# Fused encoder layer on eight cores: in the last token-block pair GpSimd's row addition goes behind the second block's root, and its store goes out on ACT's queue

## The chip, the cores and the metric

The kernel runs on all 8 cores of one Trainium2 chip, each core taking one sequence of the batch of 8. The metric is the device time in microseconds (us) of the slowest core. An engine is named as the profile names it: PE (TensorE), DVE (VectorE), ACT (ScalarE), POOL (GpSimd), SP (SyncE, which here only issues DMAs). DVEq, ACTq, POOLq and SPq are these engines' sequencers.

## The reference

A core computes one layer for its 2048 tokens of 1024 channels. A mixing sublayer (convolution, windowed attention, memory attention, gated merge) is followed by the channel sublayer. Only the end of the channel sublayer matters here:

```python
def layer_norm(x, g, b):
    xf = x.astype(jnp.float32)
    mu = jnp.mean(xf, axis=-1, keepdims=True)
    var = jnp.mean(jnp.square(xf - mu), axis=-1, keepdims=True)
    return ((xf - mu) * lax.rsqrt(var + LN_EPS)).astype(x.dtype) * g + b
...
    gate, up = jnp.split(x @ w_ffn_in, 2, axis=-1)
    ffn = (jax.nn.silu(gate) * up) @ w_ffn_out
    return layer_norm(DEEPNORM_ALPHA * x + ffn, ln2_g, ln2_b)
```

Each token's row of the output is therefore: sum, mean and variance over 1024 channels, subtract the mean and multiply by g, multiply by the reciprocal root, add b.

## The kernel before, in words

The 2048 tokens are 16 blocks of 128 (`tb` = 0 to 15), a block being one tile of 128 partitions (tokens) by 1024 float32 (channels), 512 KB. The mixing sublayer, the first layer norm and the two products of the channel sublayer follow one another, each engine's instructions in an order written out by hand. Blocks 0 to 9 of the last product are done one at a time by `f2_block`, blocks 10 to 15 in three pairs by `f2_pair`, which forms two blocks from seven half products instead of eight.

`f2_pair(14, ...)` is the last call (`last` is true), and what follows it is the end of the program. `Xa` is block 14 and `Xb` block 15. `acc` (L1516, DVE) adds a product from PSUM to a half of a block, `square` (L1521, ACT) sums the squares of a half, and `stats(t)` makes mean and variance with four DVE instructions of one element per partition (L1531, L1534, L1537, L1540) and then the root with `ln_rstd` (L1212, POOL, a power of -0.5). A block's last steps are:

- `ln_center` (L1216, DVE): subtract the mean, multiply by g
- `ln_scale` (L1220, DVE): multiply by the root, add b
- a DMA to `out` (L152, the helper `dma`, with the engine that issues it as its first argument)

For block 14 `ln_scale` isn't used. Its multiplication by the root is done by ACT (L1611) and the addition of b by POOL (L1613), which the texts below call the row addition, and SP issues the store of 512 KB. The reason is that DVE is occupied with block 15's sums at that time. Block 15 is finished behind `f2_pair` by `pair_rows(15, 2)`: two L1216 of 512 channels each, then two L1220 of 512 channels, each followed by a store of 256 KB on SP. The program ends when SP has seen the three semaphores of the `out` stores (L1779 in the kernel before).

An engine runs its instructions in program order. A token given to `run` or `dma` is a wait on another engine's semaphore. In the kernel before the row addition stands ahead of block 15's root in POOL's order:

```python
t_row = pool.run(lambda: nc.gpsimd.tensor_tensor(out=Xa, in0=Xa, in1=ln2t[1], op=ALU.add), [t_row])
dma(sp, out_d[tb * 128:(tb + 1) * 128, :], Xa, s_out[tb % 3], [t_row])
```

Of the kernel before, what the change touches and what calls it, by code (L numbers as in the profile page):

```python
# [8 lines left out]
ALU = mybir.AluOpType  # L9
# [93 lines left out]
def _build(plan):  # L103
    nc = bass.Bass("TRN2", target_bir_lowering=False)
# [26 lines left out]
    out_d = nc.dram_tensor("out", [T, D], F32, kind="ExternalOutput").ap()  # L131
# [6 lines left out]
    act = Eng(nc, nc.scalar, "act", plan)  # L138
    dve = Eng(nc, nc.vector, "dve", plan)
    pool = Eng(nc, nc.gpsimd, "pool", plan)  # L140
    sp = Eng(nc, nc.sync, "sp", plan)
# [4 lines left out]
    def new_slot(name="s"):  # L146
        _slot_n[0] += 1
        return Slot(nc, f"{name}{_slot_n[0]}")

    def dma(e, out, in_, slot, deps=()):  # L150
        e.wait(deps)
        e.eng.dma_start(out=out, in_=in_).then_inc(slot.sem, 16)  # L152
        slot.count += 16
        return slot.tok()
# [140 lines left out]
    def load_xt(k):  # L295
# [8 lines left out]
        out=ident_f[:], in_=ident_f[:], pattern=[[-1, 128]], compare_op=ALU.not_equal,  # L304
# [5 lines left out]
    for i, (bs, cm) in enumerate(((2, -1), (-3, 1))):  # L310
        t_msk = [pool.run(lambda: nc.gpsimd.affine_select(
            out=msk[:, i, :], in_=msk[:, i, :], pattern=[[0, 128]], compare_op=ALU.is_ge, fill=0.0, base=bs,
# [15 lines left out]
    for r in range(4):  # L328
        t_id4 = dve.run(lambda: nc.vector.tensor_scalar(
            out=ident4[32 * r:32 * r + 32, :], in0=ident_f[32 * r:32 * r + 32, 32 * r:32 * r + 32],  # L330
            scalar1=0.5, scalar2=None, op0=ALU.mult), [t_identf])
    t_bg = dve.run(lambda: nc.vector.tensor_scalar(
        out=bgate[:], in0=bgate[:], scalar1=0.5, scalar2=None, op0=ALU.mult), [t_small])
    t_cvec = dve.run(lambda: nc.vector.tensor_scalar(
        out=cvec[:, 4:12], in0=cvec[:, 4:12], scalar1=0.5, scalar2=None, op0=ALU.mult), [t_small])
# [755 lines left out]
    ln2t = [ln1t[:, i, :] for i in range(2)]  # L1091
# [119 lines left out]
    def ln_rstd(t3, k, out):  # L1211
        return pool.run(lambda: nc.gpsimd.tensor_tensor(  # L1212
            out=out, in0=mvt[:, k % 4, 1:2], in1=eps_t[:, 2:3], op=ALU.pow), [t3, t_eps])
# [82 lines left out]
    s_out = [new_slot("out") for _ in range(3)]  # L1296
# [178 lines left out]
    def forms(name):  # L1475
        return [t for k, t in t_form.items() if k[0] == name]
# [22 lines left out]
    def f2_pair(tb, fill, counts):  # L1499
        last = tb == 14  # L1500
# [4 lines left out]
        Xa, Xb = HB[tb], HB[tb + 1]  # L1505
# [4 lines left out]
        def product(bk, A, B, first, deps):  # L1510
            for j in range(11):
                tk = mm(ps[:, bk, :], A(j), B(j), first and j == 0, j == 10, deps if j == 0 else (), inc=(j == 10), onto=not first)
            return tk

        def acc(X, cols, bk, deps, scalar=ALPHA, total=None):
            return dve.run(lambda: nc.vector.scalar_tensor_tensor(  # L1516
                out=X[:, cols], in0=X[:, cols], scalar=scalar, in1=ps[:, bk, :], op0=ALU.mult, op1=ALU.add,
                accum_out=total), deps)
# [5 lines left out]
        def filler(i):  # L1524
            for _ in range(counts[i]):
                if fill:
                    fill.pop(0)()

        def stats(t):
            st, mv = stt[:, t % 4, :], mvt[:, t % 4, :]  # L1530
            t3 = dve.run(lambda: nc.vector.tensor_scalar(  # L1531
                out=mv[:, 0:1], in0=sm[t][0], scalar1=sm[t][1], scalar2=1.0 / D, op0=ALU.add, op1=ALU.mult), [h[t]])
            pair_tok["mean", t] = t3
            t4 = dve.run(lambda: nc.vector.scalar_tensor_tensor(  # L1534
                out=mv[:, 1:2], in0=mv[:, 0:1], scalar=mv[:, 0:1], in1=eps_t[:, 0:1],
                op0=ALU.mult, op1=ALU.subtract), [t3, t_eps])
            t5 = dve.run(lambda: nc.vector.tensor_scalar(  # L1537
                out=st[:, 3:4], in0=st[:, 1:2], scalar1=st[:, 2:3], scalar2=1.0 / D, op0=ALU.add, op1=ALU.mult),
                [sq[t, 0], sq[t, 1]])
            t6 = dve.run(lambda: nc.vector.tensor_tensor(out=mv[:, 1:2], in0=st[:, 3:4], in1=mv[:, 1:2], op=ALU.subtract), [t4, t5])  # L1540
            pair_tok["rs", t] = ln_rstd(t6, t, rs16[:, 16 + t:17 + t])
            pair_tok["sq", t] = [sq[t, 0], sq[t, 1]]
# [35 lines left out]
        def p7():  # L1578
            t = product(x, lambda j: actT[j][:, b], lambda j: T3[:, j], False, [r6, forms("T3"), sa["3"]])
            t = acc(Xb, H, x, [t, r5], 1.0, sm[tb + 1][1])  # L1580
            h[tb + 1] = [t]
            square(tb + 1, 1, Xb, H, t)
            return t

        def p3():
            t = product(z, lambda j: S[:, 2, j], lambda j: w2[11 + j][:, H], False, [r5, sa["4a"], sa["4b"]])
            t = acc(Xa, H, z, [t, r6], 1.0, sm[tb][1])
            banks.release(z, t)
            h[tb].append(t)
            square(tb, 1, Xa, H, t)  # L1590

        A22, T4j = (lambda j: actT[11 + j][:, b]), (lambda j: T4[:, j])
        if not last:
            r7 = p7()
            filler(4)
            p3()
            filler(5)
            stats(tb)
            t = product(x, A22, T4j, False, [r7, forms("T4")])
            t = acc(Xb, L, x, [t, hb_tok[tb + 1]], ALPHA, sm[tb + 1][0])  # L1600
            banks.release(x, t)
        else:
            p3()
            filler(4)
            stats(tb)
            center, scale = pair_rows(tb)
            center()
            p7()
            t = r8 = acc(Xb, L, x, [hb_tok[tb + 1]])
            banks.release(x, t)  # L1610
            t_row = act.run(lambda: nc.scalar.activation(Xa, Xa, AF.Identity, scale=rs16[:, 16 + tb:17 + tb]),  # L1611
                            [pair_tok["y", tb, 0], pair_tok["rs", tb]])
            t_row = pool.run(lambda: nc.gpsimd.tensor_tensor(out=Xa, in0=Xa, in1=ln2t[1], op=ALU.add), [t_row])  # L1613
            dma(sp, out_d[tb * 128:(tb + 1) * 128, :], Xa, s_out[tb % 3], [t_row])
            w, dw = banks.alloc(1)
            t = product(w, A22, T4j, True, [dw, forms("T4")])
            t = acc(Xb, L, w, [t, r8], 1.0, sm[tb + 1][0])
        h[tb + 1].append(t)
        square(tb + 1, 0, Xb, L, t)
        while fill:  # L1620
            fill.pop(0)()
        stats(tb + 1)
        pair_tok["done", tb] = e_state["f2"] = pe.tok()

    def pair_rows(tb, parts=1):
        X, n = HB[tb], D // parts
        out = []
        for i in range(parts):
            c = slice(i * n, i * n + n)
            out.append(lambda c=c: pair_tok.__setitem__(("y", tb, c.start), ln_center(  # L1630
                X[:, c], ln2t[0][:, c], tb, [pair_tok["sq", tb], pair_tok["mean", tb], e_state["ln2"]])))
        for i in range(parts):
            c = slice(i * n, i * n + n)

            def scale(c=c):
                t = ln_scale(X[:, c], X[:, c], rs16[:, 16 + tb:17 + tb], ln2t[1][:, c], [pair_tok["rs", tb], pair_tok["y", tb, c.start]])
                dma(sp, out_d[tb * 128:(tb + 1) * 128, c], X[:, c], s_out[tb % 3], [t])
            out.append(scale)
        return out
# [133 lines left out]
    for tb in (10, 12):  # L1773
        f2_pair(tb, rows + pair_sums(tb + 2, pair_tok.get(("done", tb - 2), mid_done)), counts)
        rows = pair_rows(tb) + pair_rows(tb + 1)
    f2_pair(14, rows, counts)
    for f in pair_rows(15, 2):
        f()
# [69 lines left out]
```

How the kernel before makes its waits and increments, by code:

```python
    def wait(self, deps):  # L45
        last = {}
        for tok in _flat(deps):
            k = id(tok[1] if tok[0] == "E" else tok[0])
            if k not in last or last[k][-1] < tok[-1]:
                last[k] = tok
        for tok in last.values():
            if tok[0] == "E":
                _, src, v = tok
                k = id(src)
                if self.seen.get(k, 0) >= v:
                    continue
                self.seen[k] = v
                src.needed.add(v)
                if self.plan is not None:
                    self.eng.wait_ge(src.sem, src.vmap[v])
            else:
                sem, val = tok
                k = id(sem)
                if self.seen.get(k, 0) >= val:
                    continue
                self.eng.wait_ge(sem, val)
                self.seen[k] = val
# [1 line left out]
    def run(self, fn, deps=(), inc=True):  # L69
        self.wait(deps)
        ins = fn()
        if inc:
            self.v += 1
            if self.plan is None or self.v in self.plan[self.name]:
                ins.then_inc(self.sem, 1)
                self.real += 1
                self.vmap[self.v] = self.real
            return ("E", self, self.v)
        return None
# [70 lines left out]
    def dma(e, out, in_, slot, deps=()):  # L150
        e.wait(deps)
        e.eng.dma_start(out=out, in_=in_).then_inc(slot.sem, 16)
        slot.count += 16
        return slot.tok()
```

## Time and profile before

| | us |
|---|---|
| median of 3 runs | 972.08 |
| lowest and highest of the 3 | 971.94, 972.39 |
| the profiled execution's own time | 972.42 |
| its span on the slowest core (first to last instruction) | 971.4 |
| DVE, ACT, POOL busy in that span | 631.5, 437.5, 260.2 |

The profile shows one execution, on the slowest core (core 3). The time of that execution is 1.0 above its span and 0.34 above the median of the runs. All times of rows are counted from the span's start on core 3. The end of the span is what this change touches, so the rows below are almost all of its last 10 us; the busy shares of the whole span say little of it.

### The profile page before, as it was taken

To read this page: it belongs to the slowest core of one execution; us is meant where nothing else is said; L and a number is where in the kernel's file an instruction comes from. 1 tells how busy PE (TensorE), PEld (TensorE's weight loads), DVE (VectorE), ACT (ScalarE), POOL (GpSimd) and SP (SyncE) were. 2 spreads that over 40 slices of the span, in tenths; PEclk is the share of its full clock that TensorE was granted. 3 is DMA by queue.
4 is the path that set the end of the run, shared out by engine and by line. 5 is a ranking of instruction groups with operands and counts; after the bars stand their busy time and mean duration, and the time that the engine had idled before them with its cause. 6 is when DMAs were issued, how large, how long until landed. Compare 5 with 4: busy or idle time off the path is not lost.

```text
span 971.4 us, 16466 instructions; the slowest of 8 cores (966.9 to 971.4 us)
## 1 busy us (share of the span) xinstructions
PE 937.4 (97%) x5501; PEld 437.3 (45%) x5501; DVE 631.5 (65%) x1049; ACT 437.5 (45%) x720; POOL 260.2 (27%) x281
## 2 busy tenths in 40 slices
PE   3999999999999999999999999999999999999996
PEld 1454544553445444444445444444444444444442
DVE  1313476665777757565669798886565666664887
ACT  1125657575663444444457456655110444443111
POOL 3200000111135335343333245543200133333002
PEclk9999999998999999999999999999999999999999
DMA  9998134482439999710668176675533323220312
GB/s 132 163 176 160 24 76 102 64 151 51 66 65 127 119 142 129 103 65 2 131 205 337 31 158 170 165 175 129 173 130 112 111 90 114 85 93 7 131 65 87
DMA packets 39683, 112.12 MB, mean 115 GB/s; under 512 B 4976, under 2 KB 16888, under 8 KB 38608
## 3 DMA queue, kind: packets, MB, share of 16 engines
q0 software_dynamic: 11104, 41.16, 29.2%
q1 hardware_dynamic: 28496, 69.91, 22.7%
q8 instruction: 45, 0.74, 0.3%
q14 instruction: 38, 0.31, 0.1%
HBM read 132.49 MB, written 30.47 MB: 168 GB/s over the span
## 4 chain that ended last, share of the span: by engine, by line
PE 88%; DMA 4%; ACT 3%; DVE 2%; issue 2%; POOL 0%; DVEq 0%; ACTq 0%; POOLq 0%; SPq 0%
PE ps L238 87%; DMA arena<-w_q 2%; DMA arena<-xt 1%; ACT arena L604 1%; DMA gexp_scratch<-arena 1%; PE ps L1283 1%; ACT arena L652 1%; DVE arena L597 0%; ACT arena L607 0%; PE ps L767 0%; PE ps L695 0%; POOL arena L152 0%; ACT arena L731 0%; ACT arena L1521 0%; DVE arena L826 0%
## 5 line engine op out<-in xcount | busy, mean ns | idle before, releaser
L238 PE MATMUL ps<-arena 128*128 128x512 bf16 (+5 forms) x5091 | 921.2, 359 | 23.3 <-DMA arena<-xt 14.6
L238 PEld LDWEIGHTS ps<-arena 128*128 128x128 bf16 (+2 forms) x5091 | 417.2, 98 | 510.1 <-issue 66.8
L1332 ACT COPY arena<-ps 128x512 f32<-128x512 f32 x132 | 76.5, 587 | 132.0 <-PE ps L238 132.0
L1342 POOL TENSOR_TENSOR arena<-arena 128x512 bf16<-128x512 f32 x66 | 89.6, 1358 | 142.0 <-DVE arena L1335 141.9
L1335 DVE TENSOR_TENSOR arena<-arena,ps 128x512 f32<-128x512 f32 x132 | 88.0, 684 | 39.8 <-PE ps L238 39.6
L947 POOL TENSOR_TENSOR arena<-arena 128x512 f32<-128x512 f32 (+1 forms) x48 | 63.8, 1337 | 104.3 <-DVE arena L938 104.1
L1198 ACT ACTIVATE arena<-arena 128x1024 bf16<-128x1024 f32 x26 | 27.5, 1058 | 93.6 <-DVE arena L1647 87.5
L938 DVE SCALAR_TENSOR_TENSOR arena<-arena,ps 128x512 f32<-128x512 f32 x72 | 49.2, 683 | 23.9 <-ACT arena L934 17.1
L1212 POOL TENSOR_TENSOR rs<-mvt,eps_t 128x1 f32<-128x1 f32 x32 | 25.9, 809 | 132.6 <-DVE mvt L1208 90.6
L930 DVE TENSOR_TENSOR arena<-arena,ps 128x512 f32<-128x512 f32 x54 | 37.0, 686 | 35.3 <-ACT arena L927 19.7
L927 ACT COPY arena<-ps 128x512 f32<-128x512 f32 x54 | 31.6, 586 | 55.9 <-PE ps L238 55.9
L152 POOL DMA_DIRECT2D arena<-w_g x21 | 11.3, 546 | 168.5 <-PE ps L238 167.3
L652 ACT ACTIVATE arena<-ps 128x1024 bf16<-128x1024 f32 x46 | 46.6, 1025 | 14.6 <-PE ps L238 14.3
L934 ACT ACTIVATE arena<-arena,bgate_sb 128x512 f32<-128x512 f32 x54 | 39.0, 723 | 31.2 <-DVE arena L930 31.2
L655 DVE TENSOR_TENSOR arena<-arena 128x1024 bf16<-128x1024 bf16 x46 | 33.3, 725 | 29.4 <-ACT arena L652 29.3
L814 DVE TENSOR_TENSOR arena<-arena 128x512 bf16<-128x512 bf16 x53 | 46.4, 875 | 6.6 <-DVE arena L813 1.4
L1220 DVE SCALAR_TENSOR_TENSOR arena<-arena,rs 128x1024 f32<-128x1024 f32 (+1 forms) x32 | 45.7, 1432 | 1.2
L1216 DVE SCALAR_TENSOR_TENSOR arena<-arena,mvt 128x1024 f32<-128x1024 f32 (+1 forms) x33 | 41.9, 1273 | 0.9 <-DVE mvt L1208 0.2
L1338 ACT ACTIVATE arena<-arena 128x512 f32<-128x512 f32 x66 | 41.9, 635 | 0.4 <-DVE arena L1335 0.4
L813 DVE TENSOR_TENSOR arena<-arena 128x1024 bf16<-128x1024 bf16 x53 | 37.7, 711 | 0.2 <-DMA arena<-w_bf_cache 0.2
L359 ACT CAST arena<-ps 128x512 bf16<-128x512 f32 (+1 forms) x32 | 18.3, 572 | 39.8 <-PE ps L238 39.8
L1241 DVE SCALAR_TENSOR_TENSOR arena<-arena,ps 128x1024 f32<-128x1024 f32 x16 | 19.4, 1217 | 14.8 <-PE ps L238 14.7
(120 smaller groups left out, 577.9 us busy)
## 6 DMA issues: line engine op xcount, KB each, us to landing
arena<-w_bf_cache SPq DMA_DIRECT2D x44, 512.0 KB, 4.2
arena<-u_scratch SPq DMA_DIRECT2D x64, 135.0 KB, 3.7
arena<-x SPq DMA_DIRECT2D x16, 512.0 KB, 13.3
y_scratch<-arena SPq DMA_DIRECT2D x16, 512.0 KB, 7.0
arena<-y_scratch SPq DMA_DIRECT2D x16, 512.0 KB, 5.1
out<-arena SPq DMA_DIRECT2D x15, 512.0 KB, 2.6
arena<-w_f POOLq DMA_DIRECT2D x22, 256.0 KB, 4.8
arena<-w_g POOLq DMA_DIRECT2D x9, 512.0 KB, 19.3
```

The costliest lines, as they stand in the source:

```text
L238: return pe.run(lambda: nc.tensor.matmul(out, lhsT, rhs, start=start, stop=stop, skip_group_check=onto), deps, inc)
L652: t_p = act.run(lambda: nc.scalar.activation(flat, bank2(b), AF.Exp, scale=0.125), [tk, PTw_free[rp], btab["t"]])
L814: t2 = dve.run(lambda: nc.vector.tensor_tensor(out=S[:, 2, :], in0=B[:, 2, :], in1=S[:, 0, :], op=ALU.subtract), [t1])
L934: return act.run(lambda: nc.scalar.activation(buf, src, AF.Tanh, bias=bgate[:, dc:dc + 1], scale=0.5), [deps, t_bg])
L938: t_y = dve.run(lambda: nc.vector.scalar_tensor_tensor(out=buf, in0=buf, scalar=1.0, in1=ps[:, bk, :], op0=ALU.add, op1=ALU.mult), [tk, t_th])
L947: t = pool.run(lambda: nc.gpsimd.tensor_tensor(out=out, in0=acc, in1=buf, op=ALU.add), [t_acc, t_y])
L1216: return dve.run(lambda: nc.vector.scalar_tensor_tensor(out=buf, in0=buf, scalar=mvt[:, k % 4, 0:1], in1=tab, op0=ALU.subtract, op1=ALU.mu ...
L1220: return dve.run(lambda: nc.vector.scalar_tensor_tensor(out=dst, in0=buf, scalar=rs, in1=tab, op0=ALU.mult, op1=ALU.add), deps)
L1332: return act.run(lambda: nc.scalar.copy(buf, ps[:, b, :]), deps)
L1335: return dve.run(lambda: nc.vector.tensor_tensor(out=buf, in0=buf, in1=ps[:, b, :], op=ALU.add), deps)
L1338: return act.run(lambda: nc.scalar.activation(buf, src, AF.Silu), deps)
L1342: return pool.run(lambda: nc.gpsimd.tensor_tensor(out=dst, in0=up, in1=gate, op=ALU.mult), deps)
```

## The change

In the last pair the row addition isn't given to POOL before the last two products' sums, but behind `stats(15)`, and so behind block 15's root. Its store is issued by ACT instead of SP.

```diff
@@ -1610,8 +1610,6 @@
             t_row = act.run(lambda: nc.scalar.activation(Xa, Xa, AF.Identity, scale=rs16[:, 16 + tb:17 + tb]),
                             [pair_tok["y", tb, 0], pair_tok["rs", tb]])
-            t_row = pool.run(lambda: nc.gpsimd.tensor_tensor(out=Xa, in0=Xa, in1=ln2t[1], op=ALU.add), [t_row])
-            dma(sp, out_d[tb * 128:(tb + 1) * 128, :], Xa, s_out[tb % 3], [t_row])
             w, dw = banks.alloc(1)
@@ -1620,6 +1618,9 @@
         while fill:
             fill.pop(0)()
         stats(tb + 1)
+        if last:
+            t_row = pool.run(lambda: nc.gpsimd.tensor_tensor(out=Xa, in0=Xa, in1=ln2t[1], op=ALU.add), [t_row])
+            dma(act, out_d[tb * 128:(tb + 1) * 128, :], Xa, s_out[tb % 3], [t_row])
         pair_tok["done", tb] = e_state["f2"] = pe.tok()
```

POOL's instructions at the end of the program, the difference between the two kernels (- is before, + is the change; L1212 are the roots, the last of them block 15's, L1613 and L1622 are the row addition):

```order
 L1212 TENSOR_TENSOR rs<-mvt,eps_t 128x1 [waits sem_dve] x8
 L1342 TENSOR_TENSOR arena<-arena 128x512 [waits sem_dve,sem_act] x33
-L1212 TENSOR_TENSOR rs<-mvt,eps_t 128x1 [waits sem_dve] x7
-L1613 TENSOR_TENSOR arena<-arena 128x1024 [waits sem_act]
-L1212 TENSOR_TENSOR rs<-mvt,eps_t 128x1 [waits sem_dve]
+L1212 TENSOR_TENSOR rs<-mvt,eps_t 128x1 [waits sem_dve] x8
+L1622 TENSOR_TENSOR arena<-arena 128x1024 [waits sem_act]
```

The row addition stood between block 14's root and block 15's, and is now POOL's last instruction.

ACT's last instructions in the changed kernel (L1521 are the sums of squares, L1611 is block 14's multiplication by its root, L152 the store):

```order
L1338 ACTIVATE arena<-arena 128x512 [waits sem_dve]
L1198 ACTIVATE arena,stt<-arena 128x1024 [waits sem_dve] x2
L1521 ACTIVATE arena,stt<-arena 128x512 [waits sem_dve]
L1521 ACTIVATE arena,stt<-arena 128x512 [waits sem_dve,sem_act] x10
L1611 ACTIVATE arena<-arena,rs 128x1024 [waits sem_pool]
L1521 ACTIVATE arena,stt<-arena 128x512 [waits sem_dve,sem_act]
L152 DMA out<-arena 128x1024 [waits sem_pool]
```

The last row is new. It is the only DMA that ACT issues in the whole program, and nothing stands behind it on ACT. On SP the two stores of block 15 now stand directly behind that of block 13. DVE's and PE's order is the same as before.

## Rows read from the trace of the kernel before

**Rows 1.** The page: its head, and busy time by engine (share of the span)

```profile
span 971.4 us, 16466 instructions; the slowest of 8 cores (966.9 to 971.4 us)
PE 937.4 (97%) x5501; PEld 437.3 (45%) x5501; DVE 631.5 (65%) x1049; ACT 437.5 (45%) x720; POOL 260.2 (27%) x281
```

**Rows 2.** Spans of the cores: the slowest and the next

```profile
core 3: 971.4 us, clock 0.994
...
core 7: 970.4 us, clock 0.997
```

**Rows 3.** The chain of waits at the end: start us, us, what

```profile
964.99 1.46 DVE mvt L1540
966.45 1.13 DVE arena L1216 x2
...
968.36 0.75 DVE arena L1220
```

**Rows 4.** Timeline of the end: start us, us, engine line op

```profile
960.09 0.16 DVE L1540 TENSOR_TENSOR mvt<-stt,mvt 128x1 f32<-128x1 f32 x1
960.16 1.28 DVE L1216 SCALAR_TENSOR_TENSOR arena<-arena,mvt 128x1024 f32<-128x1024 f32 x1
960.39 1.46 POOL L1212 TENSOR_TENSOR rs<-mvt,eps_t 128x1 f32<-128x1 f32 x1 [11.09 <-DVE mvt L1540]
...
962.82 1.13 ACT L1611 ACTIVATE arena<-arena,rs 128x1024 f32<-128x1024 f32 x1
...
964.10 2.34 POOL L1613 TENSOR_TENSOR arena<-arena 128x1024 f32<-128x1024 f32 x1 [2.25 <-ACT arena L1611]
```

**Rows 5.** Timeline, four narrow stretches from 966.4 to 969.2

```profile
966.37 0.74 DVE L1216 SCALAR_TENSOR_TENSOR arena<-arena,mvt 128x512 f32<-128x512 f32 x1
966.51 0.33 SPq L152 DMA_DIRECT2D out<-arena  x1
966.60 0.93 POOL L1212 TENSOR_TENSOR rs<-mvt,eps_t 128x1 f32<-128x1 f32 x1 [0.16 <-DVE mvt L1540]
...
967.04 0.74 DVE L1216 SCALAR_TENSOR_TENSOR arena<-arena,mvt 128x512 f32<-128x512 f32 x1
...
967.70 0.75 DVE L1220 SCALAR_TENSOR_TENSOR arena<-arena,rs 128x512 f32<-128x512 f32 x1
...
968.36 0.75 DVE L1220 SCALAR_TENSOR_TENSOR arena<-arena,rs 128x512 f32<-128x512 f32 x1
968.52 0.99 SPq L152 DMA_DIRECT2D out<-arena  x2
```

**Rows 6.** Line L152 from 966.5 on: issue ns min/median/max, landing from issue

```profile
L152 SPq DMA_DIRECT2D out<-arena x3: 332/332/333, 966.5 to 969.2; - x3
...
DMA to landing us min/median/max: 2.1/2.1/2.6
```

**Rows 7.** Stretches of stores: PE, PEld, DVE, ACT, POOL busy, PEclk, DMA share, GB/s

```profile
967.28:968.58 1.30, 0.00 (x0) 0.00 (x0) 1.30 (x3) 0.00 (x0) 0.24 (x1) 0.50 0.96 391
969.30:970.68 1.38, 0.00 (x0) 0.00 (x0) 0.00 (x0) 0.00 (x0) 0.00 (x0) 0.50 0.98 368
```

**Rows 8.** Timeline elsewhere: POOL alone; POOL first, then DVE; DVE in a row

```profile
930.03 0.55 POOL L1212 TENSOR_TENSOR rs<-mvt,eps_t 128x1 f32<-128x1 f32 x1 [11.37 <-DVE mvt L1540]
...
553.38 1.27 POOL L1342 TENSOR_TENSOR arena<-arena 128x512 bf16<-128x512 f32 x1
553.95 1.78 DVE L1220 SCALAR_TENSOR_TENSOR arena<-arena,rs 128x1024 f32<-128x1024 f32 x1
...
539.57 3.50 DVE L826 TENSOR_TENSOR arena<-arena 128x2048 bf16<-128x2048 bf16 x3
539.78 1.43 POOL L1212 TENSOR_TENSOR rs<-mvt,eps_t 128x1 f32<-128x1 f32 x1
```

**Rows 9.** Line L1220, all its instructions: duration ns min/median/max

```profile
L1220 DVE SCALAR_TENSOR_TENSOR arena<-arena,rs x32: 746/1284/2056, 503.4 to 968.4; 128x1024 f32<-128x1024 f32 x30, 128x512 f32<-128x512 f32 x2
```

**Rows 10.** Line L152 in the first 4 us: issue ns on SP

```profile
L152 SPq DMA_DIRECT2D rb<-rbp x1: 402/402/402, 1.1 to 1.1; - x1
...
L152 SPq DMA_DIRECT2D cvec_sb<-cvec x1: 2700/2700/2700, 3.4 to 3.4; - x1
```

## The prediction

> **What bounds the kernel now.** I read the page first: PE is busy for 97% of a span of 971.4 us [rows 1]. PE ends before the stretch that the change touches, so the page only says that nothing here can be won inside the body. The spans of the cores say which core sets the time: core 3, with core 7 1.0 us behind [rows 2]. The other cores have the same instructions at the end, so what the change does there it does to all of them alike. Then I read the chain of waits backwards from the last instruction. It runs over DVE alone: the variance of block 15 (L1540), 1.46 us, two L1216, two L1220 [rows 3], and then block 15's second half store. A one-element subtraction that takes 1.46 us is the odd thing to see. The same line took 0.16 for block 14 [rows 4].
>
> The timeline tells why. POOL's row addition runs from 964.10 to 966.44, and L1540, begun at 964.99, ends at 966.45, with it [rows 3, 4]. The reverse is there too: block 14's root on POOL, which takes 0.55 alone [rows 8], takes 1.46 when it begins under an L1216 that runs until 961.44, and ends 0.41 behind that [rows 4]. In the body an L1220 of 1024 channels begun at 553.95, under a POOL multiplication that ends at 554.65, takes 1.78 where the median of its line is 1.28 [rows 8, 9]. So **in these rows a DVE instruction with two inputs from SBUF and a POOL instruction don't run together; the one that came second waits for the first to end**. 1.30 us of the end (1.46 less 0.16) is such a wait, and it is what the change takes away.
>
> **What goes.** L1540 begins at 964.99 with POOL idle and ends at 965.15, 1.30 earlier. Everything behind it shifts by that: the L1216 start at 965.07 and 965.74 and the second ends at 966.48; block 15's root, which ran from 966.60 to 967.53 [rows 5], ends at 966.23; the first L1220 may begin at 966.40 instead of 967.70.
>
> **What comes.** The row addition isn't gone: its 2.34 us [rows 4] come behind the root, and DVE's two L1220 have two SBUF inputs each. Its inputs have long been there (L1611 ends at 963.95 [rows 4]), so POOL asks for it at about 966.2, while the second L1216 runs. What happens where one L1216 or L826 ends, the next DVE instruction is at hand, and POOL is waiting? The root of block 15 began under the first L1216, which ended at 967.11, and ended at 967.53, 0.42 later, in the middle of the second [rows 5]. At 539.78 POOL began in the first of three L826 in a row and was done at 541.21, while the three ran on to 543.07 [rows 8]. POOL gets in at the first boundary. So the row addition gets in at 966.48.
>
> - From the root above, 0.14 of a POOL instruction (0.55 less 0.41) lies ahead of that grant, so the row addition ends at 966.48 + 2.34 - 0.14 = 968.68.
> - The L1220 at 553.95 ended 1.08 behind POOL's end, so 0.20 of its 1.28 lay ahead. The first L1220 of 512 channels (0.75 [rows 5]) thus ends at 968.68 + 0.75 - 0.20 = 969.23 and the second 0.66 later (968.36 less 967.70), at 969.89. Before it ended at 969.11. **DVE's end is 0.78 later, not 1.30 earlier.** The 2.34 were half covered before: 0.89 of them ran beside ACT's square and L1537, and that cover is gone.
>
> **The stores.** Before, block 14's 512 KB were issued at 966.51, 0.07 behind the row addition [rows 5], and moved from 967.28 to 968.58 with the DMA engines 96% busy; the two halves of block 15, issued at 968.52 and 969.18, moved from 969.30 to 970.68 at 98% [rows 6, 7]. Between them the queues stood still. The last data were followed by 0.7 us until the span's end at 971.4 (the landing, 969.18 + 2.1 = 971.3, and SP's last waits). The price of a store is thus 0.78 from issue to first data, then 1.30 of all 16 engines for 512 KB or 0.69 for 256 KB, then 0.70.
>
> Now block 14's store is issued at 968.75, has its first data at 969.53, and the halves, issued at 969.30 and 969.96, fall into it. The engines have 1.30 + 1.38 = 2.68 us of work from 969.53 on: until 972.21, and the span ends 0.70 later, at 972.91. **That is 1.5 us more than 971.4.** By DVE alone it would have been 969.96 + 2.1 + 0.1 = 972.2, so 0.7 of the 1.5 is the stores lying on top of each other. That they go out on two queues doesn't help, as both rows of stores already keep the same 16 engines 96 to 98% busy; a gain from mixing two queues is bounded by what is left, 0.04 of 2.68, or 0.1 us.
>
> If DVE came first instead, the sum is hardly another. With the first L1220 ahead of POOL (966.40 to 967.15) the row addition ends at 969.35, its store moves from 970.20, block 15's second half adds 0.69 to its 1.30, and the span ends at 972.9. With both L1220 ahead it ends at 967.81 + 2.20 = 970.01, its store lands alone, and the span ends at 972.9 too. The row addition is serial with something in each case, and its store is last or nearly so.
>
> The Trainium skill ("SBUF — State Buffer", section "Who interferes with whom") says of this pair of engines that "Issue order, not op shape, decides who blocks". By that rule the L1220 is the later one and waits, which is the first of the three orders; the rows at 539.78 agree. Another page of it speaks against my price of the stores: the Trainium skill ("DMA: Bandwidth & Descriptors", section "Where 436 GB/s comes from") names about 358 GB/s as the HBM limit of one core. By an estimate from that page 1.05 MB would take 2.93 us and the sum would be 0.25 higher, 973.9; this trace shows 391 GB/s over a 512 KB store [rows 7], so I stay with the row.
>
> **The unknown cost** is a DMA issued by ACT, of which the trace has none. Downwards nothing is to be had beyond the 0.1 above. SP's issues take 0.33 [rows 6]. Its first one of the program took 0.40, and the longest of the burst of small loads at the start 2.70 [rows 10]. So a first issue is bounded by +0.07 and +2.37. I take +0.0 (0.07 is below what counts here): the nearest row is SP's first issue, a queue with nothing ahead of it, as ACT's is here. ACT's own work isn't delayed, as nothing stands behind the DMA. SP loses one issue of 0.33 that it had idle time for, so that is worth nothing.
>
> **Sum:** -1.30 (L1540's wait) + 2.08 (DVE waiting for the row addition, which brings its end to +0.78) + 0.7 (stores on top of each other) = +1.5 us. The profiled execution's 972.42 would become 973.9. It stands 0.34 above the median of the three runs shown, so for the median I forecast 972.08 + 1.5 = **973.6**.
>
> **Rivals.**
>
> - *The row addition and the L1220 run side by side after all.* Then POOL ends at 968.52, the halves have gone out by 969.38 (issued 967.22 and 967.88), block 14's store moves from then to 970.68 and the span ends at 971.4: no change, 972.1. It shows that even without any wait DVE's 1.3 us come to nothing, since the row addition's store takes the last place. Against it stands every overlap in the rows above. Chance 0.10.
> - *ACT's first DMA is dear* (the other side). What ACT pays above SP's 0.33 comes on the path one to one as soon as block 14's data start behind 969.53. A measurement of this kernel can tell about 0.2% from no change, 1.94 us or a time above 974.02; so this decides from 0.4 us of extra cost on. With 1.0, a bit under the middle of the bounds above, it gives 974.6. For it speaks the 2.70 us issue; against it that ACT's is alone. Chance 0.20.
> - *DVE's gain counts in full.* The last store would be issued 1.30 earlier and the time be 970.8. It needs the row addition with its store to take less than 966.2 + 2.3 + 0.07 + 2.6 = 971.2, and nothing in the profile does. Chance 0.02.
> - *The change isn't in the program as written*: excluded by the order of POOL and ACT shown above.
>
> **How the numbers follow.** My forecast has 0.68, and all three orders of POOL and DVE are in it. Its own spread is about 0.4 either way, from the runs (0.45 between lowest and highest) and the roundings. Low: 972.6, which leaves out the side-by-side case; high: 974.6, which takes in the dear DMA up to 1.0 us. Faster by over 0.2% is 0.02. Slower by over 0.2% is the dear DMA's 0.20 and 0.03 from the tail of my forecast: 0.23. Within 0.2% is the rest, 0.75.
>
> **What would show it.** L1540 of block 15 at 0.16; L1622 at about 2.3 to 2.6 from 966.2 on; the first L1220 long (2.8 instead of 0.75), the second 0.75; block 14's store issued by ACT 0.07 behind POOL's end; one unbroken stretch of DMA of about 2.7 us with 1.05 MB; the span 1.5 above before. I am wrong if the L1220 stay at 0.75 while L1622 runs, if a gap stands between ACT's issue and its data of much more than 0.8, or if the DMA engines move 1.05 MB in clearly less than 2.6 us.

## The result, and the profile after

| | us |
|---|---|
| median of 20 runs of the changed kernel | 974.19 |
| median of 20 runs of the kernel before, beside them | 972.0 |
| ratio, undisturbed runs alone | 1.0022, 95% interval 1.0016 to 1.0028 |
| forecast | 973.6, range 972.6 to 974.6 |

The change costs 2.1 us (0.22%), with 1.6 to 2.7 as the interval. 0.2% is 1.94 us, so the measurement leaves open whether it is "slower by over 0.2%". It doesn't leave open that the kernel is slower. The medians are over all 20 runs; 1 run of the changed kernel and 3 of the kernel before had one die at a lower granted clock (1007 us and more), and "undisturbed" means without these.

The last instructions of the changed kernel, on its slowest core (core 6). This is the timeline in narrow stretches: start us, us, engine line. The rows answer to [rows 3 to 5]; that core is 1.45 us earlier in its work than core 3 was before (L1531 begins at 962.10 instead of 963.55), so times have to be read from there.

```profile
962.10 0.21 DVE L1531 TENSOR_SCALAR mvt<-hsum,mvt 128x1 f32<-128x1 f32 x1
...
963.54 0.16 DVE L1540 TENSOR_TENSOR mvt<-stt,mvt 128x1 f32<-128x1 f32 x1
963.61 0.74 DVE L1216 SCALAR_TENSOR_TENSOR arena<-arena,mvt 128x512 f32<-128x512 f32 x1
963.84 0.92 POOL L1212 TENSOR_TENSOR rs<-mvt,eps_t 128x1 f32<-128x1 f32 x1 [3.45 <-DVE mvt L1540]
...
964.28 0.74 DVE L1216 SCALAR_TENSOR_TENSOR arena<-arena,mvt 128x512 f32<-128x512 f32 x1
964.74 2.48 POOL L1622 TENSOR_TENSOR arena<-arena 128x1024 f32<-128x1024 f32 x1
964.94 2.83 DVE L1220 SCALAR_TENSOR_TENSOR arena<-arena,rs 128x512 f32<-128x512 f32 x1
...
967.29 0.37 ACTq L152 DMA_DIRECT2D out<-arena  x1
```

L1540 has lost its wait (0.16 for 1.46), and the first L1220 has got one: 2.83 for 0.75. It ends at 967.77, 0.55 behind the row addition's end at 967.22. The row addition began under the second L1216, which ended at 965.02. Counted from there, 2.34 less 0.14 of a POOL instruction (the prediction's two terms) gives 967.22, its measured end. So it got in when the L1216 ended, and L1220, which began 0.20 behind it, stood behind it.

The chain of waits of the same kernel and core, its end: start us, us, what

```profile
963.70 1.13 DVE arena L1216 x2
...
964.94 0.14 DVE arena L1220
965.08 2.61 issue
967.69 0.74 DVE arena L1220
```

The chain knows only semaphores, and the wait for access has none: 2.61 us stand there as "issue". Where "issue" is long behind the beginning of an instruction, the duration of that instruction has to be compared with others of its shape.

The stores: line L152, then the stretches in which their data moved (columns as in [rows 7]: busy time by engine, PEclk, DMA share, GB/s)

```profile
L152 SPq DMA_DIRECT2D out<-arena x2: 332/400/467, 967.8 to 968.5; - x2
L152 ACTq DMA_DIRECT2D out<-arena x1: 374/374/374, 967.3 to 967.3; - x1
...
DMA to landing us min/median/max: 2.9/3.0/3.0
```

```profile
968.17:969.46 1.29, 0.00 (x0) 0.00 (x0) 0.26 (x1) 0.00 (x0) 0.00 (x0) 0.50 1.01 402
969.46:970.98 1.52, 0.00 (x0) 0.00 (x0) 0.00 (x0) 0.00 (x0) 0.00 (x0) 0.50 0.93 346
968.17:970.98 2.81, 0.00 (x0) 0.00 (x0) 0.26 (x1) 0.00 (x0) 0.00 (x0) 0.50 0.96 372
```

All 1.05 MB go in one unbroken stretch of 2.81 us, from the first packet's start to the last one's end. The halves land about 3.0 us behind their issue, where it was 2.1 [rows 6].

**How the experiments are compared.** Cores and executions differ in the body by some us (in the profiled execution the spans are 968.6 to 971.6), and a change of one us drowns in that. The end alone is far steadier. The *tail* is the time from the start of block 15's mean (L1531, or L1532 where lines were added) to the span's end, on each of the 8 cores of the profiled execution. The table is worked out from the traces. Four of the kernels ran once only (no_row_addition 972.11 us, no_store_14 976.26, b_from_psum 973.17, variance_one_input 973.08), and only their tails are used.

| kernel | tail, median of 8 cores | lowest to highest | against before |
|---|---|---|---|
| before | 7.84 | 7.82 to 8.00 | |
| changed | 9.56 | 9.39 to 9.70 | +1.72 |
| order_only_sp | 9.45 | 9.34 to 10.04 | +1.61 |
| act_store_only | 7.93 | 7.82 to 7.99 | +0.09 |
| no_store_14 | 8.59 | 8.59 to 8.77 | +0.75 |
| no_row_addition | 6.53 | 6.51 to 6.68 | -1.31 |
| b_from_psum | 8.04 | 7.82 to 8.53 | +0.20 |
| variance_one_input | 7.75 | 7.69 to 8.13 | -0.09 |
| variance_g_psum | 7.33 | 7.17 to 7.47 | -0.51 |
| split_addition | 7.11 | 7.09 to 7.16 | -0.73 |

The tail can't show what changed ahead of it. For the kernels with 9 runs or more the runs give a second reading that can: the mean of the eight cores' spans, averaged over the undisturbed runs. It is less scattered than the slowest core's time. Against the kernel before, measured beside them, and with a 95% interval worked out from these runs:

| kernel | mean span of a core | against before |
|---|---|---|
| order_only_sp | 970.4 beside 968.9 | +1.5 (1.1 to 1.9) |
| act_store_only | 968.7 beside 968.9 | -0.15 (-0.5 to 0.2) |
| variance_g_psum | 968.3 beside 969.2 | -0.8 (-1.2 to -0.5) |
| split_addition | 968.2 beside 969.2 | -1.0 (-1.3 to -0.6) |

### The profile page after: what moved, and what is told of

Its sections match the earlier page's. It is cut to its first block, busy times and chain, and to the rows that moved or that the text cites. A ratio compares the mean times of both kernels' runs of the same rounds, so it can differ in the third digit from the quotient of the medians.

```text
span 971.6 us, 16466 instructions; the slowest of 8 cores (968.6 to 971.6 us)
## 1 busy us (share of the span) xinstructions
PE 936.4 (96%) x5501; PEld 436.9 (45%) x5501; DVE 632.9 (65%) x1049; ACT 437.7 (45%) x720; POOL 259.5 (27%) x281
## 4 chain that ended last, share of the span: by engine, by line
PE 88%; DMA 3%; issue 3%; DVE 3%; ACT 2%; POOL 0%; DVEq 0%; ACTq 0%; POOLq 0%; SPq 0%
PE ps L238 87%; DMA arena<-xt 2%; ACT arena L604 1%; DMA arena<-w_bf_cache 1%; PE ps L1283 1%; ACT arena L652 1%; DMA arena<-w_glu 1%; DVE arena L597 0%; ACT arena L607 0%; PE ps L695 0%; DVE arena L813 0%; PE ps L767 0%; POOL arena L152 0%; ACT arena L731 0%; DVE arena L814 0%
## 5 line engine op out<-in xcount | busy, mean ns | idle before, releaser
L1212 POOL TENSOR_TENSOR rs<-mvt,eps_t 128x1 f32<-128x1 f32 x32 | 25.9, 809 | 135.9 <-DVE mvt L1208 90.6
L152 POOL DMA_DIRECT2D arena<-w_g x21 | 11.3, 546 | 168.7 <-PE ps L238 167.5
L655 DVE TENSOR_TENSOR arena<-arena 128x1024 bf16<-128x1024 bf16 x46 | 33.4, 728 | 29.3 <-ACT arena L652 29.2
L1220 DVE SCALAR_TENSOR_TENSOR arena<-arena,rs 128x1024 f32<-128x1024 f32 (+1 forms) x32 | 47.8, 1497 | 1.2
L1216 DVE SCALAR_TENSOR_TENSOR arena<-arena,mvt 128x1024 f32<-128x1024 f32 (+1 forms) x33 | 42.0, 1274 | 0.9 <-DVE mvt L1208 0.2
L813 DVE TENSOR_TENSOR arena<-arena 128x1024 bf16<-128x1024 bf16 x53 | 39.7, 750 | 0.6 <-DMA arena<-w_bf_cache 0.6
```

The costliest lines, as they stand in the source:

```text
L813: t1 = dve.run(lambda: nc.vector.tensor_tensor(out=S[:, 0:2, :], in0=B[:, 1:3, :], in1=B[:, 0:2, :], op=ALU.subtract), [dep])
L1216: return dve.run(lambda: nc.vector.scalar_tensor_tensor(out=buf, in0=buf, scalar=mvt[:, k % 4, 0:1], in1=tab, op0=ALU.subtract, op1=ALU.mu ...
L1220: return dve.run(lambda: nc.vector.scalar_tensor_tensor(out=dst, in0=buf, scalar=rs, in1=tab, op0=ALU.mult, op1=ALU.add), deps)
```

## The experiments

My theory: the row addition and DVE's L1220 exclude each other, and behind that the three stores lie on top of each other. The rival: ACT's only DMA is dear.

### Order alone, store on SP

```diff
-            dma(act, out_d[tb * 128:(tb + 1) * 128, :], Xa, s_out[tb % 3], [t_row])
+            dma(sp, out_d[tb * 128:(tb + 1) * 128, :], Xa, s_out[tb % 3], [t_row])
```

> The row addition behind block 15's root as in the change, but its store stays on SP. I compare tails: from the start of block 15's mean (L1531) to the span's end, 7.83 us before and 9.49 in the changed kernel. If the shared access of POOL and DVE and the stores on top of each other are the whole loss, the tail is 9.4 (ACT's first data came 0.88 behind its issue instead of SP's 0.78, so 0.1 less than the change), and the time is 1.5 to 2 us above before. If ACT's queue is the dear part, the tail falls to 9.0 or less and the time to within 1 us of before.

Measured: tail 9.45, time 973.51 beside 971.94, ratio 1.0017 (interval 1.0007 to 1.0027). The loss is there without ACT's queue. Core 0:

```profile
962.92 2.48 POOL L1622 TENSOR_TENSOR arena<-arena 128x1024 f32<-128x1024 f32 x1
963.12 3.49 DVE L1220 SCALAR_TENSOR_TENSOR arena<-arena,rs 128x512 f32<-128x512 f32 x2
965.47 1.63 SPq L152 DMA_DIRECT2D out<-arena  x3
```

The two L1220 take 3.49 together instead of 1.41, as in the changed kernel. One core (core 7) has a tail of 10.04, the longest of all. DVE and the issues are on time there; its last packet ends 0.25 later than on most cores, and the landing takes 3.5 us where the others' last landings took 2.8 to 3.2. What slows its stores stays open.

### ACT's queue alone

The row addition stays where it was, and the DMA on ACT stands behind `stats(15)` in the program, so that nothing on ACT waits behind it.

```diff
-            dma(sp, out_d[tb * 128:(tb + 1) * 128, :], Xa, s_out[tb % 3], [t_row])
...
         stats(tb + 1)
+        if last:
+            dma(act, out_d[tb * 128:(tb + 1) * 128, :], Xa, s_out[tb % 3], [t_row])
```

> The row addition stays ahead of block 15's root as before; only its store goes out on ACT's queue. If the order is the cause, block 14's store is moved by 968.9 as before, the L1540 of block 15 still takes 1.46, and the tail is 7.8 to 7.9, the time that of before within 0.3 us. If ACT's queue is dear, the tail is 8.2 or more.

Measured: tail 7.93, time 972.58 beside 971.94 over all runs and 971.77 beside 971.88 over the undisturbed ones, ratio 1.0001 (0.9991 to 1.001). Line L152 on core 0:

```profile
L152 SPq DMA_DIRECT2D out<-arena x2: 332/332/332, 967.2 to 967.9; - x2
L152 ACTq DMA_DIRECT2D out<-arena x1: 373/373/373, 965.2 to 965.2; - x1
```

ACT's issue takes 0.37 where SP's takes 0.33, and it costs nothing that shows here. The rival falls. What ACT's queue does cost is seen core by core: in the changed kernel block 14's first data come 6.02 to 6.07 behind the tail's start, in order_only_sp 5.96 to 6.02, and on each core ACT's are 0.05 to 0.06 later than SP's. The medians of the tails differ by 0.11 (9.56 less 9.45), which is less than the cores differ among themselves.

### The row addition left out

```diff
-            t_row = pool.run(lambda: nc.gpsimd.tensor_tensor(out=Xa, in0=Xa, in1=ln2t[1], op=ALU.add), [t_row])
```

> The changed kernel with the row addition left out (block 14 is stored without adding b). With nothing on POOL to wait for, L1540 takes 0.16, both L1220 take 0.75, block 14's store is gone before block 15's begin, and the tail is 7.83 - 1.30 = 6.5 us. If something other than the row addition (another place in DVE's order, the second queue) made the loss, L1220 stays long or the tail above 7.

Measured: tail 6.53. Its one time, 972.11, says nothing against that: core 1, its slowest, has a tail of 6.53 like the others, but reaches it 5.2 us later than core 0 does. Core 0:

```profile
959.88 0.16 DVE L1540 TENSOR_TENSOR mvt<-stt,mvt 128x1 f32<-128x1 f32 x1
959.95 1.41 DVE L1216 SCALAR_TENSOR_TENSOR arena<-arena,mvt 128x512 f32<-128x512 f32 x2
960.18 0.93 POOL L1212 TENSOR_TENSOR rs<-mvt,eps_t 128x1 f32<-128x1 f32 x1 [3.45 <-DVE mvt L1540]
961.28 1.41 DVE L1220 SCALAR_TENSOR_TENSOR arena<-arena,rs 128x512 f32<-128x512 f32 x2
```

This is the gain that the wait of 1.30 is worth when nothing takes its place: 1.31. ACT's queue is still in this kernel, so it is the row addition, with the time at which it lets block 14's store go, that turns -1.31 into +1.72. The two aren't separated here: without the row addition that store is issued at 958.92, long before block 15's. The next run separates them.

### Block 14's store left out

```diff
-            dma(act, out_d[tb * 128:(tb + 1) * 128, :], Xa, s_out[tb % 3], [t_row])
```

> The changed kernel with block 14's store left out; the row addition stays where the change put it. L1220 still takes 2.83. If the stores on top of each other cost 0.7 to 0.9 us of the loss, the halves of block 15 land 2.1 behind their issue and the tail is 8.6. If DVE's late end is the whole loss, the tail stays at 9.4 to 9.5.

Measured: tail 8.59, where 8.6 was expected. Core 0:

```profile
962.74 2.48 POOL L1622 TENSOR_TENSOR arena<-arena 128x1024 f32<-128x1024 f32 x1
962.95 3.49 DVE L1220 SCALAR_TENSOR_TENSOR arena<-arena,rs 128x512 f32<-128x512 f32 x2
965.85 0.99 SPq L152 DMA_DIRECT2D out<-arena  x2
...
DMA to landing us min/median/max: 2.0/2.0/2.0
```

So DVE's late end is 0.75 of the loss and the pile of stores 0.97 (9.56 less 8.59). Here nothing but block 15's stores is on the queues, and block 14's output isn't written. Its single time of 976.26 comes from core 5, which has a tail of the same 8.59 and a span of 974.5.

### b of block 15 from PSUM

In the last pair ACT copies b (512 channels a bank) into two free banks while it has nothing else to do, and block 15's `ln_scale` reads it there.

```diff
+        if last:
+            for name, i in [('b', 1)]:
+                for half in range(2):
+                    k, dk = banks.alloc(1)
+                    tk = act.run(lambda: nc.scalar.copy(ps[:, k, :], ln2t[i][:, half * 512:(half + 1) * 512]), [dk, e_state["ln2"]])
+                    banks.release(k, tk)
+                    ps_tab[name, half * 512] = (ps[:, k, :], tk)
...
-rs16[:, 16 + tb:17 + tb], ln2t[1][:, c], [pair_tok["rs", tb], pair_tok["y", tb, c.start]])
+rs16[:, 16 + tb:17 + tb], tab("b", 1, c), [pair_tok["rs", tb], pair_tok["y", tb, c.start], dep("b", c)])
```

> The changed kernel, with b of block 15 copied into PSUM beforehand, so that its two L1220 have one SBUF input each. If POOL and DVE wait for each other only over two SBUF inputs, both L1220 take 0.75 or less while the row addition runs for 2.3 to 2.5, the halves are gone first, and block 14's store is last: tail 5.27 (its issue behind L1531) + 0.88 + 1.5 + 0.6 = 8.2 to 8.3. If any DVE instruction waits for POOL, L1220 stays at 2.8 and the tail at 9.5. In neither case is it under before's 7.8: the row addition behind the root is too late by itself.

Measured: tail 8.04. Core 1:

```profile
964.09 2.49 POOL L1630 TENSOR_TENSOR arena<-arena 128x1024 f32<-128x1024 f32 x1
964.29 1.41 DVE L1220 SCALAR_TENSOR_TENSOR arena<-arena,rs,ps 128x512 f32<-128x512 f32 x2
965.11 0.99 SPq L152 DMA_DIRECT2D out<-arena  x2
966.65 0.37 ACTq L152 DMA_DIRECT2D out<-arena  x1
```

The same two L1220 in the same place beside the same row addition: 1.41 with one tensor from SBUF, 3.49 with two. This is the plainest evidence of what the wait hangs on. That the row addition reads the same b, and that this is what they wait over, is excluded by the waits of L1540 before (statistics only) and of L1216 in the next experiment (block 15 and g), which share no tensor with it. The tail was to be 8.2 to 8.3; I had put ACT's issue at 5.27 behind L1531, where it stands at 5.11 here and at 5.19 in the changed kernel. The highest two of the eight tails, 8.43 and 8.53, are again cores with slow landings (3.3 to 3.4 for block 14's store). And as expected it doesn't beat the kernel before: with L1220 free, block 14's store is last.

### The last variance step with one tensor input

This one and the next two start from the kernel before, with the row addition ahead of the root.

```diff
-            t6 = dve.run(lambda: nc.vector.tensor_tensor(out=mv[:, 1:2], in0=st[:, 3:4], in1=mv[:, 1:2], op=ALU.subtract), [t4, t5])
+            if t == 15:
+                t6 = dve.run(lambda: nc.vector.tensor_scalar(
+                    out=mv[:, 1:2], in0=st[:, 3:4], scalar1=mv[:, 1:2], scalar2=None, op0=ALU.subtract), [t4, t5])
+            else:
+                t6 = dve.run(lambda: nc.vector.tensor_tensor(out=mv[:, 1:2], in0=st[:, 3:4], in1=mv[:, 1:2], op=ALU.subtract), [t4, t5])
```

> The kernel before, with block 15's last variance step (the L1540) written as a subtraction of a per-partition scalar, one SBUF tensor in place of two. If the wait belongs to the second SBUF input, this step takes 0.21 beside the row addition, and the wait moves to the L1216 behind it, which ends with POOL's end + 0.55: tail 7.7. If the wait belongs to DVE as a whole or the scalar counts as an input, the step still takes 1.4 to 1.5 and the tail stays 7.8.

Measured: tail 7.75. Core 1:

```profile
962.35 2.34 POOL L1617 TENSOR_TENSOR arena<-arena 128x1024 f32<-128x1024 f32 x1 [2.25 <-ACT arena L1615]
...
963.24 0.21 DVE L1541 TENSOR_SCALAR mvt<-stt,mvt 128x1 f32<-128x1 f32 x1
963.37 2.52 DVE L1216 SCALAR_TENSOR_TENSOR arena<-arena,mvt 128x512 f32<-128x512 f32 x2
964.64 0.99 POOL L1212 TENSOR_TENSOR rs<-mvt,eps_t 128x1 f32<-128x1 f32 x1
```

The step takes 0.21 beside the row addition, as L1531 and L1537 take with nothing beside them, so a scalar from SBUF doesn't count as a second input. The wait has moved one instruction on: the two L1216 take 2.52 instead of 1.40. Removing the wait of one instruction isn't worth more than the distance to the next one that needs the same access.

### The variance step, and g from PSUM

As the last one, with `[('g', 0)]` in the loop of b_from_psum and `tab("g", 0, c)` in `ln_center`.

> As variance_one_input, and g of block 15 read from PSUM, so that no DVE instruction of block 15 waits for the row addition. L1216 takes 0.75 or less beside it, the root starts at POOL's end and takes 0.55, and L1220 follows 0.6 earlier than before: tail 7.2 to 7.3, time 0.6 under before (0.06%, at the edge of what rounds can tell). If waits come back in another place, the tail stays at 7.7 or more.

Measured: tail 7.33; 971.4 beside 972.51, ratio 0.9991 (0.9982 to 1.0). Core 1:

```profile
960.30 2.35 POOL L1625 TENSOR_TENSOR arena<-arena 128x1024 f32<-128x1024 f32 x1 [2.25 <-ACT arena L1623]
...
961.33 1.40 DVE L1216 SCALAR_TENSOR_TENSOR arena<-arena,mvt,ps 128x512 f32<-128x512 f32 x2
962.61 0.55 POOL L1212 TENSOR_TENSOR rs<-mvt,eps_t 128x1 f32<-128x1 f32 x1
...
963.33 1.41 DVE L1220 SCALAR_TENSOR_TENSOR arena<-arena,rs 128x512 f32<-128x512 f32 x2 [0.60 <-POOL rs L1212]
```

Nobody waits for access any more. DVE now waits 0.60 for the root, by a semaphore, since POOL does the root behind the row addition. The copies into PSUM aren't free of cost ahead of the tail: the last sum (L1517) now waits 0.19 for PE, and didn't before. The mean span of a core, which has that in it, is 0.8 shorter all the same.

### The row addition in two halves around the root

As the last one, with b from PSUM too, and:

```diff
-            t_row = pool.run(lambda: nc.gpsimd.tensor_tensor(out=Xa, in0=Xa, in1=ln2t[1], op=ALU.add), [t_row])
-            dma(sp, out_d[tb * 128:(tb + 1) * 128, :], Xa, s_out[tb % 3], [t_row])
+            t_row = pool.run(lambda: nc.gpsimd.tensor_tensor(out=Xa[:, L], in0=Xa[:, L], in1=ln2t[1][:, L], op=ALU.add), [t_row])
+            dma(sp, out_d[tb * 128:(tb + 1) * 128, L], Xa[:, L], s_out[tb % 3], [t_row])
...
         stats(tb + 1)
+        if last:
+            t_row = pool.run(lambda: nc.gpsimd.tensor_tensor(out=Xa[:, H], in0=Xa[:, H], in1=ln2t[1][:, H], op=ALU.add), [t_row])
+            dma(sp, out_d[tb * 128:(tb + 1) * 128, H], Xa[:, H], s_out[tb % 3], [t_row])
```

> As variance_g_psum, b of block 15 from PSUM too, and the row addition in two halves with block 15's root between them, a store of 256 KB behind each on SP. The root ends near 2.4 behind L1531 instead of 3.98, so L1220 starts 1.2 earlier than before, and the second half of the addition (1.27) runs beside it without delaying it. The stores then bound the end: three of 256 KB from 4.4 behind L1531 on, 2.1 of the 16 engines, then 0.6: tail 7.1 to 7.2, time 0.7 under before. If the stores did not pile up it would be 6.6; if the waits come back, 7.8.

Measured: tail 7.11; 971.67 beside 972.51, ratio 0.9991 (0.9979 to 1.0002). Core 1:

```profile
963.97 1.26 POOL L1625 TENSOR_TENSOR arena<-arena 128x512 f32<-128x512 f32 x1 [2.25 <-ACT arena L1623]
...
965.23 0.55 POOL L1212 TENSOR_TENSOR rs<-mvt,eps_t 128x1 f32<-128x1 f32 x1
965.30 3.07 SPq L152 DMA_DIRECT2D out<-arena  x4
965.74 1.26 POOL L1636 TENSOR_TENSOR arena<-arena 128x512 f32<-128x512 f32 x1
966.31 1.40 DVE L1220 SCALAR_TENSOR_TENSOR arena<-arena,rs,ps 128x512 f32<-128x512 f32 x2
```

This is what the change was after: the root goes ahead of (half of) the row addition and DVE isn't stopped. The median tail is 0.73 shorter than before, and the longest of the eight (7.16) is under the shortest of before (7.82). In the time of the slowest core it shows as 0.9991, with an interval that just reaches over 1, so there it isn't settled. The mean span of a core is 1.0 shorter (0.6 to 1.3), and that is clear of noise.

## Why the prediction was right

The time lies in the range, and every step that the forecast named is in the profile. Step by step, counted from the start of L1531 (forecast, then core 6 of the changed kernel):

- *L1540 at 0.16*: 0.16.
- *The row addition gets in when the second L1216 ends*, and ends at 5.13: 5.12. POOL gets in at the first boundary. The rule of the Trainium skill ("SBUF — State Buffer", section "Who interferes with whom") on issue order agrees: L1622 begins at 964.74, L1220 at 964.94, and L1220 waits.
- *First L1220 done at 5.68, second at 6.34*: 5.66 and 6.33. By no_store_14 DVE's part is +0.75 where I had +0.78.
- *Row addition's store issued at 5.20, first data at 5.98*: 5.19 and 6.07. The price of 0.78 from issue to first data was core 3's; on core 6 SP's store of the kernel before took 0.83 and ACT's takes 0.88. So ACT's queue costs 0.05 on the same core, where I had taken 0.
- *2.68 us of the DMA engines at 96 to 98%, then 0.70 to the end, in all 3.38*: 3.42 (data from 968.17 to 970.98, the span's end at 971.6). The first 1.29 us moved about 512 KB at 402 GB/s, as priced. The estimate by the HBM limit from the Trainium skill ("DMA: Bandwidth & Descriptors", section "Where 436 GB/s comes from"), 2.93 us for all three in place of 2.68, would make this sum 3.63, and the measured 3.42 is nearer to the row's 3.38. Against the page's 358 GB/s stand 402 in the first stretch here, 346 in the second and 372 over both.

The sum was +1.5 and the tail grew by 1.7. The term that was too small is the stores, +0.7 for a measured 0.97. The 16 engines' work was priced right. The second stretch of the changed kernel took 1.52 at 93%, but the 1.38 at 98% of [rows 7] stop 0.22 short of the last packet's end. Up to that end, the kernel before has

```profile
969.30:970.90 1.60, 0.00 (x0) 0.00 (x0) 0.00 (x0) 0.00 (x0) 0.00 (x0) 0.50 0.87 328
```

so the halves took no longer in the changed kernel. With block 14's store left out the last packet ends 8.10 behind the tail's start, with it 8.9: 0.8 of the 0.97. The rest, nearly 0.2, lies between the last packet's end and the span's end. That took 0.48 to 0.51 on seven cores of no_store_14 and 0.48 to 0.79 in the changed kernel. My 0.70 for it holds 0.22 of data and 0.48, core 3's value, which is at the short end. What lengthens it on other cores, and more often when the stores lie together, the runs don't show.

One sentence of the prediction was too wide: that a DVE instruction with two inputs from SBUF and a POOL instruction "don't run together". Block 15's root, let in when the first L1216 ended (964.35 on core 6), was done at 964.76, and the second L1216 ran from 964.28 in its usual 0.74 beside it. So a one-element POOL instruction that gets in at a boundary cost DVE nothing, though its record is 0.92 long; in these rows it is the long POOL instructions that hold DVE up.

The runs' ratio gives 2.1, 0.4 more than the tails. Its interval (1.6 to 2.7) takes in 1.7, and nothing ahead of the tail was changed but for line numbers and the ACT queue itself. The mean span of a core was 970.6 in the 19 undisturbed runs, against 968.9 and 969.2 in the two sets of runs of the kernel before that the experiments have, so +1.4 to +1.7. Those sets weren't measured beside it, so this only suggests that the 0.4 is chance of the slowest core; it isn't shown. It decides on which side of 0.2% the change lies, so my 0.75 for "within 0.2%" was a little too sure, given that the sum stood only 0.4 away from the bound.

974.19 is 0.6 above the forecast and 0.4 under the top of the range. That the mechanism was right isn't luck, as each of its steps was measured. The size is less sure: the sum was made from core 3's rows and fits that core (a tail of 9.39 for 9.36 forecast), but is 0.2 under the median tail and 0.6 under the runs.

The rivals: ACT's first DMA isn't dear (act_store_only). Side by side doesn't happen with two inputs from SBUF (2.83 for 0.75), and does with one (b_from_psum), with the end that I gave for that rival, no gain. DVE's gain in full needed the row addition gone (no_row_addition).

## What to carry to other kernels

Moving work off an engine's critical place only pays if its new place is cheaper: here the row addition overlapped 0.9 us of semaphore waits before, and afterwards only the last 0.3 us of an L1216. When two engines wait for each other without a semaphore, look for one-element instructions that take as long as their neighbour's big one, and take away the second tensor input from SBUF (a table in PSUM, a per-partition scalar) before reordering. And here the stores issued close together at the end were paid by their sum, on two queues (changed) as on one (order_only_sp); send off what is ready while the engines compute.

## What the runs showed that I had not expected

A subtraction whose second operand is a per-partition scalar in SBUF doesn't wait for POOL (0.21), the same one with two tensors does (1.46), though both read the same two elements a partition. And the tail of a program is steadier by far than its time: the 8 cores of split_addition lie within 0.07 us in the tail and within 5.1 us in their spans (965.5 to 970.6). Not every kernel's tail is that steady (b_from_psum's cores lie 0.7 apart, order_only_sp's too), and it leaves out what happens ahead of it. A change of one us in a kernel of a thousand is read best in the tail and in the mean span of all cores over many runs, and only poorly in the slowest core's time.
